# Column sums of a modulation accumulator: four transposes and a VectorE reduction in place of products with a ones vector

## What was changed

For halves 8 to 15 (first block's passes) nothing changes. For the other 36 halves that VectorE steps make, TensorE transposes the four 128x128 blocks of `acc` into one PSUM bank of 512 columns; VectorE sums each block over its 128 columns into a small tile, drains, and adds the bias.

```diff
+        hsum = sb("hsum", [P, 8])
...
+        def in_passes(v):
+            return ATT_V0 <= v < EARLY_HALVES
+
         def half_sum(pe, v, bank):
...
             for c in range(4):
-                ins = nc.tensor.matmul(PS[:, bank, c:c + 1], acc[:, v % 2, c * P:(c + 1) * P], ones[:, 0:1],
-                                       start=True, stop=True)
+                a = acc[:, v % 2, c * P:(c + 1) * P]
+                if in_passes(v):
+                    ins = nc.tensor.matmul(PS[:, bank, c:c + 1], a, ones[:, 0:1], start=True, stop=True)
+                else:
+                    ins = nc.tensor.transpose(PS[:, bank, c * P:(c + 1) * P], a, ident)
             ins.then_inc(*ada_sum.up)
 
         def half_out(dve, v, bank):
...
-            nc.vector.tensor_tensor(dst, PS[:, bank, 0:4], s1[:, b0:b0 + 4], ALU.add).then_inc(*ada_out.up)
+            if in_passes(v):
+                nc.vector.tensor_tensor(dst, PS[:, bank, 0:4], s1[:, b0:b0 + 4], ALU.add).then_inc(*ada_out.up)
+                return
+            h4 = hsum[:, 4 * (v % 2):4 * (v % 2) + 4]
+            nc.vector.tensor_reduce(h4, PS[:, bank].rearrange("p (c n) -> p c n", c=4), AX.X, ALU.add)
+            dve.drain()
+            nc.vector.tensor_tensor(dst, h4, s1[:, b0:b0 + 4], ALU.add).then_inc(*ada_out.up)
```

## The program it belongs to

```python
mod = jax.nn.silu(c) @ w_ada[l] + b_ada[l]            # first block: 6*D columns, D = 1024
sh1, sc1, gt1, sh2, sc2, gt2 = jnp.split(mod[:, None, :], 6, axis=-1)
...
for l in range(DEPTH_2):                              # second part: 2 layers, 9*D columns each
    mod = cond @ ada_w[l] + ada_b[l]
    sh1, sc1, ga1, sh2, sc2, ga2, sh3, sc3, ga3 = [m[:, None, :] for m in jnp.split(mod, 9, axis=-1)]
    n = _modulate(_rms_norm(h, norm_g[l, 0]), sh1, sc1)
    h = h + 0.5 * ga1 * _swiglu(n, ffn_w_in[l, 0], ffn_w_out[l, 0])
    ...                                               # token mixing, then a second feed-forward
```

## Baseline

| what | value |
|---|---|
| median of 3 executions | 2030.01 us (2023.62 to 2030.46) |
| span of the profiled execution | 2027.0 us |
| PE (TensorE matmul) busy | 1927.8 us, 95% |
| PEld (TensorE weight load) busy | 1716.6 us, 85% |
| DVE (VectorE) busy | 1377.5 us, 68% |
| ACT (ScalarE) busy | 987.9 us, 49% |
| POOL (GpSimd) busy | 85.2 us, 4% |
| half_sum's matmuls (L345), PE | 42.6 us, 352 instructions for 44 halves |
| half_out (L354), DVE | 6.8 us, 44 instructions |

### Profiler output for the unedited kernel

The page is one execution under the profiler, slowest core; times in us unless marked ns, Lnnn a source line. Parts: engine busy times, 40 slices in busy tenths (PEclk is TensorE's granted clock), DMA queues, the critical chain, the costliest instruction groups (busy, mean ns, idle before and its releaser), DMA issues.

```text
span 2027.0 us, 29852 instructions
## 1 busy us (share of the span) xinstructions
PE 1927.8 (95%) x12628; PEld 1716.6 (85%) x12656; DVE 1377.5 (68%) x1463; ACT 987.9 (49%) x1147; POOL 85.2 (4%) x107
## 2 busy tenths in 40 slices
PE   7989989999997999999998999999999999989998
PEld 3977778888886999899877899989998997769997
DVE  4889668899896877766345787777766452465444
ACT  3356457777775434454444433353335444445342
POOL 1330100000001000000000000000001000000000
PEclk9989989999998999999998999999999999899999
DMA  8555449998994787565212587659774541134554
GB/s 364 210 212 220 174 167 348 351 375 342 351 371 185 281 301 269 221 237 185 86 71 96 203 331 294 246 194 334 290 267 150 184 185 65 63 114 179 186 187 156
DMA packets 63877, 458.42 MB, mean 226 GB/s; under 512 B 7040, under 2 KB 7296, under 8 KB 8832
## 3 DMA queue, kind: packets, MB, share of 16 engines
q1 hardware_dynamic: 63744, 456.51, 59.6%
HBM read 455.43 MB, written 1.05 MB: 225 GB/s over the span
## 4 chain that ended last, share of the span: by engine, by line
PE 58%; issue 24%; DVE 11%; ACT 4%; DVEq 1%; DMA 1%; POOL 1%; POOLq 0%; SPq 0%; ACTq 0%
PE PS L359 16%; PE PS L361 16%; PE PS L360 16%; DVE acc L332 4%; DVE wlo L286 3%; ACT whi L280 2%; PE PS L345 1%; PE PS L1257 1%; PE PS L967 1%; PE PS L1329 1%; PE PS L1341 1%; PE PS L2082 1%; POOL Z L491 0%; DMA raw<-in_stream 0%; PE PS L939 0%
## 5 line engine op out<-in xcount | busy, mean ns | idle before, releaser
L286 DVE TENSOR_TENSOR wlo<-raw,whi 128x2048 fp32r<-128x2048 f32 x282 | 646.9, 2296 | 334.4 <-ACT whi L280 329.2
L280 ACT ACTIVATE whi<-raw 128x2048 fp32r<-128x2048 f32 x282 | 538.6, 1913 | 351.8 <-PE PS L361 308.5
L359 PE MATMUL PS<-whi,hhi 128*128 128x256 f32 (+1 forms) x1568 | 505.4, 322 | 25.7 <-DVE wlo L286 13.3
L360 PE MATMUL PS<-wlo,hhi 128*128 128x256 f32 (+1 forms) x1568 | 493.5, 315 | 0.0
L361 PE MATMUL PS<-whi,hlo 128*128 128x256 f32 (+1 forms) x1568 | 493.1, 314 | 0.0
L359 PEld LDWEIGHTS PS<-whi,hhi 128*128 128x128 f32 x1568 | 304.1, 194 | 50.6 <-issue 22.4
L359 PE MATMUL PS<-hhi,whi 128*128 128x256 f32 x1152 | 326.9, 284 | 2.9 <-DVE mod L354 2.9
L361 PE MATMUL PS<-hhi,wlo 128*128 128x256 f32 x1152 | 326.0, 283 | 0.0
L360 PE MATMUL PS<-hlo,whi 128*128 128x256 f32 x1152 | 325.9, 283 | 0.0
L361 PEld LDWEIGHTS PS<-whi,hlo 128*128 128x128 f32 x1568 | 303.7, 194 | 17.4
L360 PEld LDWEIGHTS PS<-wlo,hhi 128*128 128x128 f32 x1568 | 304.2, 194 | 15.6
(11 more groups left out here) (398 smaller groups left out, 1777.4 us busy)
## 6 DMA issues: line engine op xcount, KB each, us to landing
raw<-in_stream SPq DMA_DIRECT2D x285, 1024.0 KB, 4.9
ada<-in_ada SPq DMA_DIRECT2D x92, 1024.0 KB, 4.9
ada<-in_stream SPq DMA_DIRECT2D x48, 1024.0 KB, 4.9
raw<-in_ada SPq DMA_DIRECT2D x3, 1024.0 KB, 15.5
xs<-in_x SPq DMA_DIRECT2D x1, 1024.0 KB, 11.5
Z<-in_ada SPq DMA_DIRECT2D x1, 1024.0 KB, 19.4
Z<-in_ctx SPq DMA_DIRECT2D x1, 1024.0 KB, 10.7
masks<-in_masks SPq DMA_DIRECT2D x2, 512.0 KB, 9.6
```

Source lines behind the costliest of these rows:

```text
L280: nc.scalar.activation(whi[:, s], src, ACT.Copy).then_inc(hi_ready, 1)
L286: nc.vector.tensor_tensor(wlo[:, s], src, whi[:, s].bitcast(F32), ALU.subtract).then_inc(lo_ready, 1)
L359: nc.tensor.matmul(out_, ah, bh, start=start, stop=False, skip_group_check=check)
L360: nc.tensor.matmul(out_, ah, bl, start=False, stop=False, skip_group_check=check)
```

## Forecast, written ahead of the run

It took TensorE to set the pace in the feed-forwards. 13 us spared less about 4 to 5 us of new waits left some 8 to 9 us, so 2021.5 us, range 2011 to 2032 us.

## Measured

Run time stayed within half a per cent, up by 0.28%.

The changed kernel takes 2034.4 us (median of 18 executions, 2029.89 to 2042.9); the kernel before took 2029.37 us beside it (18 executions, 2023.62 to 2032.46). The ratio is 1.0028, 95% interval 1.0019 to 1.0038: slower by about 5 us, where 2021.5 us was forecast. The profiled execution, timed at 2032.2 us, has a span of 2030.5 us (before: 2027.0).

The account below looks back on a forecast made before the run.

Parts of the forecast that it names:

- the pacemaker of the feed-forwards: Feed-forwards, 1160 to 1250 us: TensorE busy 88.88 of 90 us, VectorE 71.37, so what TensorE is spared comes off the end.
- the spared instructions: TensorE, each half: four transposes at 0.43 us replace eight one-column instructions at 0.82 us, sparing 12 us over 30 feed-forward halves.
- VectorE's reduction: VectorE, each changed half: a 512-column reduction from PSUM, 0.69 us, plus a drain; some 0.75 us a half, 27 us in all.
- VectorE's idle fifth: Feed-forwards: most of VectorE's 27 us of added work should vanish in the time VectorE is idle.
- the five places where TensorE already waited for `half_out`: TensorE's five waits for half_out, 2.9 us in total, grow by 0.75 us each, 3 to 4 us.
- the four halves in the first block's projections: First block's projections: VectorE busy 48.32 of 55 us, much in sequence, so these halves may cost up to 2 us net.
- The way to the other side: VectorE's 0.75 us shows in most halves: 27 us delay against 14 us spared, about 2043 us; slower by over 0.5%: 0.07.

## Afterwards

### Why the prediction was wrong

The prediction took TensorE as the pacemaker of the feed-forwards, valued the spared instructions, and priced VectorE's reduction. All three hold. Four transposes cost TensorE 0.46 us less per half than eight one-column products (0.39 us forecast), some 13.8 us over the 30 feed-forward halves; with the transposes alone and the summing left out the kernel took 2018.2 us, about 11 us less than before. The reduction with its drain made `half_out`, the step in which VectorE adds the bias and writes a half's columns, 0.77 us longer (0.75 forecast).

The step that failed was this: most of VectorE's added work should vanish in VectorE's idle fifth, and only the five places where TensorE already waited for `half_out` would wait 0.75 us longer, 3 to 4 us in all. The idle fifth of an engine says nothing about the order of its work. A feed-forward runs in groups of 256 hidden columns, one half in each. `half_out` has to end before TensorE may start the next group's products, and on VectorE it stood behind a 2.29 us weight conversion and a 0.69 us subtraction. The slack there can be read from the trace of before: `half_out` ended at 1275.11 us and the next products began at 1275.89, 0.78 us. And the change eats it from both sides: TensorE arrives 0.46 us earlier and VectorE ends 0.77 us later, 1.23 us in all. So in eleven groups without a wait one of 0.49 us arose (the step from 0.23 to 0.72 us), and in group 2 of the three feed-forwards, where there was no slack, the step grew from 1.13 to 2.35 us. Waits for `half_out` went from five places and 2.9 us to sixteen and 12.3 us, 9.4 us more where 3 to 4 were forecast.

Added up by the traces: 11 x 0.49 + 3 x 1.22 in groups 2 to 7, 2.2 us in group 1 of two feed-forwards (steps from 0.51 to 1.51 and from 0.64 to 1.79 us), and 1.3 us at the last down products of the three (a wait for a weight conversion, its step from 0.97 to 1.41 us, and as long with the summing left out): 12.5 us. A product after such a wait also starts with a step of 0.22 us in place of 0.11. That uses up the 13.8 us: the second and third of these feed-forwards last 415.7 us after the change and 415.3 before, taken between the starts of the same weight conversions.

The main cause of the measured outcome is therefore the place of the reduction on VectorE, not its cost or the transposes. With `half_out` moved ahead of the conversion in groups 2 to 8, and nothing else changed, the kernel took 2018.2 us, 0.9943 of before (0.9927 to 0.996) and 16 us less than the change; the same reductions on the same engine then cost nothing that is seen in the feed-forwards. With the move in group 2 alone it took 2027.8 us, with the move in groups 3 to 8 alone 2027.6 us, both the time of before: each of the two sorts of waits weighs about as much as the other.

That makes it no faster than before; two smaller things make it slower. First, the four halves in the first block's projections: there VectorE runs one task after another, and the attention passes began at 113.03 instead of 110.45 us, of which 1.8 us were left at 480 us (1.5 and 2.5 in two other executions). The prediction had up to 2 us for it. With these four halves put back to products with ones the passes began at 110.2 us again, though the median (2036.3 us) did not show the gain above the spread. Second, and not foreseen, TensorE's clock. In the profiled execution of the kernel before it stays at 2.4 GHz throughout these feed-forwards, but for the first 5 us of the first one. An execution of the changed kernel at 2032.4 us has one stretch of 3.4 us at half clock in them, one at 2038.0 us has four; each costs 1.5 us (the group from 1192.0 us took 19.54 us, the same group at full clock 18.04). In the latter three of the four begin at the 2.35 us steps before group 3's products; that the waits bring the clock down is argued from these places, not shown by a run of its own.

The profiled execution of the change adds up: 3.5 us longer than the one of before, of which 1.6 us had arisen by 621 us, ahead of the feed-forwards, and 2.0 us arose in the three feed-forwards (1.5 of them by the half-clock stretch); the stages between and behind them took 0.2 us less.

The way to the other side that the prediction named, VectorE's reduction in front of the next group's products, is what happened; its price, 27 us of delay against 14 us spared, was too high: the delay was 16 us (2034.4 against 2018.2). That the reductions behind the old products with ones took 2043.7 us, next to the 2043 us named, is luck: nothing is spared there, and 6.0 us of its 15 lie outside the feed-forwards with halves, at a lower clock.

The two moves nearly add up, once the half-clock stretches are taken off at 1.5 us each. Against the kernel before, the three feed-forwards then take 0.5 us more with the change, 5.1 us less with the move in group 2 (one stretch taken off), 5.9 us less with the move in groups 3 to 8 (three) and 12.5 us less with both (none), each in one profiled execution: 5.6 and 6.4 us from the change against 13.0 together.

What stays open: what decides whether a wait is followed by a half-clock stretch. Seven of the changed kernel's 18 executions lie at 2037.6 us or more; with only group 2's waits kept, or only the later ones, eleven executions each spread over 4.6 and 2.0 us.

### What to carry to other kernels

Before moving work to an engine with idle time, look for who waits for its result: measure the distance from the end of that result to the instruction that needs it, and take off what the other engine will now arrive earlier. Where the distance is short, put the added work ahead of long tasks that nobody needs yet; here this turned a loss of 5 us into a gain of 11 us at the same work. Check each kind of place by itself: with one of the two kinds mended, the time only came back to that of before. And a median over executions that fall in two groups can hide a gain; compare group with group and look at the clock.

### What the runs showed of the hardware

At 2.4 GHz four float32 transposes of 128x128 blocks start 0.11 us apart (0.35 to 0.44 us from the first to the next product), with a mean duration of 277 ns in the rows; eight one-column float32 matmuls took 0.81 us, at a mean duration of 242 ns. Here neither duration is the price.

A short wait can cost more than itself: a TensorE wait of about 2 us was followed in some executions by 3.4 us at half clock, 1.5 us more, and in others at the same place by none. The Trainium skill's page "TensorE: Matmul & The Clock Gate" (Part 1: The HAM clock gate) says that the throttled state is the default, that activity releases it, and that the number of slow matmuls differs from run to run; the executions of one kernel, with clocks from 0.969 to 0.977 and times from 2029.9 to 2042.9 us, agree with the last point. The same page (Part 4: PE-mode transpose) says that transposes do not count as activity in the way matmuls do. By that rule the transposes themselves could bring the clock down; two executions speak against it here, behind the first products of the feed-forwards with halves: one of the kernel with all transposes and no reduction shows no half-clock stretch there, one of the kernel with reductions and no transposes there shows two.
